# Two block kernel in fp32 pairs: Gh, Gl, the landing tiles and raw declared right behind X in SBUF

**Profile.** How to read it: one execution, slowest core, us unless ns; L and a number is a source line. 1 busy time by engine, 2 the same in 40 slices (tenths; PEclk the granted TensorE clock), 3 DMA queues, 4 the chain that set the end, 5 groups by cost and what they waited for, 6 DMA issues and landing times.

```text
span 2775.7 us, 34822 instructions
## 1 busy us (share of the span) xinstructions
PE 2635.2 (95%) x14522; PEld 2154.8 (78%) x14522; DVE 1471.1 (53%) x2020; ACT 1000.5 (36%) x1326; POOL 109.3 (4%) x118
## 2 busy tenths in 40 slices
PE   5998999998989999989999999899998989899996
PEld 2676888887878888878888888688887877688885
DVE  8967555555453333455555554743336666733335
ACT  3533222223233122255555554322223544422221
POOL 4800000000000000000000000000000000000000
PEclk7998999999999999999999999999999999999998
DMA  5054554432323222222222222123221122132220
GB/s 235 2 212 162 195 198 182 182 122 68 103 87 121 91 91 91 91 84 69 81 71 78 69 69 92 61 98 115 91 91 54 61 90 71 68 121 91 91 91 31
DMA packets 44104, 282.69 MB, mean 102 GB/s; under 512 B 6049, under 2 KB 6433, under 8 KB 17842
## 3 DMA queue, kind: packets, MB, share of 16 engines
q1 hardware_dynamic: 38018, 238.01, 24.2%
q0 software_dynamic: 5936, 42.51, 4.2%
HBM read 278.41 MB, written 2.10 MB: 101 GB/s over the span
## 4 chain that ended last, share of the span: by engine, by line
PE 88%; DVE 9%; ACT 2%; issue 1%; DMA 0%; DVEq 0%; ACTq 0%
PE PS L583 21%; PE PS L584 21%; PE PS L585 21%; PE PS L675 4%; PE PS L677 4%; PE PS L676 4%; PE PS L756 1%; PE PS L696 1%; PE PS L697 1%; PE PS L698 1%; PE PS L744 1%; PE PS L736 1%; PE PS L733 1%; DVE Wl L1905 1%; PE PS L555 1%
## 5 line engine op out<-in xcount | busy, mean ns | idle before, releaser
L583 PE MATMUL PS<-Hl,Wh 128*128 128x512 f32 x1440 | 566.5, 393 | 43.9 <-DVE Hl L1715 23.7
L584 PE MATMUL PS<-Hh,Wl 128*128 128x512 f32 x1440 | 565.4, 393 | 0.0
L585 PE MATMUL PS<-Hh,Wh 128*128 128x512 f32 x1440 | 564.8, 392 | 0.0
L1019 ACT CAST Wh<-raw 128x2048 fp32r<-128x2048 f32 (+2 forms) x164 | 294.7, 1845 | 395.2 <-PE PS L585 380.3
L583 PE MATMUL PS<-Gl,Wh 128*128 128x512 f32 x1120 | 435.8, 389 | 0.0
L585 PE MATMUL PS<-Gh,Wh 128*128 128x512 f32 x1120 | 435.7, 389 | 0.0
L584 PE MATMUL PS<-Gh,Wl 128*128 128x512 f32 x1120 | 435.7, 389 | 0.0
L1382 DVE TENSOR_TENSOR Wl<-raw,Wh 128x2048 fp32r<-128x2048 f32 (+2 forms) x164 | 355.6, 2210 | 71.2 <-ACT Wh L1019 71.1
L583 PEld LDWEIGHTS PS<-Hl,Wh 128*128 128x128 f32 x1440 | 273.8, 190 | 106.7 <-issue 49.5
L584 PEld LDWEIGHTS PS<-Hh,Wl 128*128 128x128 f32 x1440 | 273.7, 190 | 57.0
L585 PEld LDWEIGHTS PS<-Hh,Wh 128*128 128x128 f32 x1440 | 273.5, 190 | 57.1
(11 more groups left out here) (393 smaller groups left out, 3491.1 us busy)
## 6 DMA issues: line engine op xcount, KB each, us to landing
raw<-wstream SPq DMA_DIRECT2D x152, 1024.0 KB, 5.6
raw<-wstream SPq DMA_DIRECT2D x64, 768.0 KB, 4.4
adab<-adaw POOLq DMA_DIRECT2D x40, 1024.0 KB, 6.3
raw<-wstream SPq DMA_DIRECT2D x20, 512.0 KB, 4.3
raw<-adap SPq DMA_DIRECT2D x4, 1024.0 KB, 9.8
ada_land<-adap SPq DMA_DIRECT2D x4, 1024.0 KB, 19.2
X<-xT SPq DMA_DIRECT2D x1, 2048.0 KB, 7.8
XU<-xU SPq DMA_DIRECT2D x1, 2048.0 KB, 14.5
```

What stands on the lines that cost most here:

```text
L583: mm(o, Wh[:, s, c0:c0 + P], xl[:, k, :], start=k == 0, stop=False)
L584: mm(o, Wl[:, s, c0:c0 + P], xh[:, k, :], start=False, stop=False)
L585: last = mm(o, Wh[:, s, c0:c0 + P], xh[:, k, :], start=False, stop=k == kt - 1)
L1019: nc.scalar.copy(w_high(p, h, widths[h]), raw[:, h, 0:widths[h]]).then_inc(split_h, 1)
```

**Old kernel.**

| | us |
|---|---|
| time, median of 3 runs | 2777.45 (2774.26 to 2777.49) |
| time of the profiled execution | 2777.45 |
| its span in the profile | 2775.7 |
| PE busy | 2635.2 (95%) |
| DVE busy | 1471.1 (53%) |
| ACT busy | 1000.5 (36%) |
| POOL busy | 109.3 (4%) |
| mean granted TensorE clock | 0.973 of full |

**Computes.**

```python
def first_block(x, c, ...):
    c_act = jax.nn.silu(c)
    for i in range(DEPTH):
        mods = c_act @ w_ada[i] + b_ada[i]
        sh1, sc1, g1, sh2, sc2, g2 = [m[:, None, :] for m in jnp.split(mods, 6, axis=-1)]
        h = modulate(rms_norm(x, norm1_g[i]), sh1, sc1)
        mix = s5_mixer(h, ...) if i % 2 == 0 else short_conv_mixer(h, ...)
        x = x + g1 * mix
        h = modulate(rms_norm(x, norm2_g[i]), sh2, sc2)
        x = x + g2 * swiglu(h, w_ffn_in[i], w_ffn_out[i])
    return rms_norm(x, final_g)

def second_block(x, ...):
    for i in range(DEPTH):
        y = dilated_attention_mixer(x, ...) if i % 2 == 0 else hgrn2_mixer(x, ...)
        x = layer_norm(DEEPNORM_ALPHA * x + y, ln_mix_g[i], ln_mix_b[i])
        y = squared_relu_mlp(x, ffn_w_up[i], ffn_w_down[i])
        x = layer_norm(DEEPNORM_ALPHA * x + y, ln_ffn_g[i], ln_ffn_b[i])
    return x
```

**Modification.** The declarations of ada_land, Gh, Gl and raw move up, from behind Rn to right behind X. Tiles get their SBUF addresses in the order of declaration. So these tiles change places with cst, MODS, NRM, AM, LNP, CW, HG, LB, S5D, sq and Rn. ada_land still lies on the bytes that Gh and Gl get next. No instruction, size, semaphore or order of issue is edited.

```diff
         X = sb("X", [P, KT, T])
+        land = ExitStack()
+        ada_land = [sb("ada_land" + str(i), [P, HALF], c=land) for i in range(4)]
+        land.close()
+        Gh = sb("Gh", [P, KT, T], F32R)
+        Gl = sb("Gl", [P, KT, T], F32R)
+        raw = sb("raw", [P, 2, HALF])
         cst = sb("cst", [P, 3 * P + 4])
         ident, ones_d, ones_h = cst[:, 0:P], cst[:, P:2 * P], cst[:, 2 * P:3 * P]
         MODS = sb("MODS", [P, 96])
...
         sq = sb("sq", [P, 2, T])
         Rn = sb("Rn", [P, T])
-        land = ExitStack()
-        ada_land = [sb("ada_land" + str(i), [P, HALF], c=land) for i in range(4)]
-        land.close()
-        Gh = sb("Gh", [P, KT, T], F32R)
-        Gl = sb("Gl", [P, KT, T], F32R)
-        raw = sb("raw", [P, 2, HALF])
         PS = ctx.enter_context(nc.psum_tensor("PS", [P, 8, 512], F32))
```

**Outcome.** Slower: a run takes 0.9% more time than it did.

The kernel after the change takes 2801.72 us, the median of four runs (2800.05 to 2803.1); before it took 2777.38 us, the median of four too. The ratio is 1.009, with a 95% interval of 1.0073 to 1.0107. So a change that moves addresses alone costs 24 us.

A forecast was written before the change was run, and what follows sets the result against it. The prediction took TensorE to bound the kernel where the moved tiles are read; with no instructions, waits or bytes changed, its terms summed to 0 us on the path, perhaps 1 us either way, giving 2776.5 us, range 2767 to 2784.

The forecast's parts named there:

- Instructions, waits, bytes and order stay: Whole kernel: only addresses move, with instructions removed 0, waits removed 0, bytes moved 0, and no newly overlapping tiles.
- TensorE bounds the kernel where the moved tiles are read: Matmuls on Gh and Gl: no idle time before them, and the chain that ended last is 88% PE.
- The moving operand is read as the same contiguous 2 KB rows, so the same pace: Matmuls on Gh and Gl: expected to stay at 227 ns each, three in 0.68 us from start to start.
- It would end slower if the new start made the moving reads dearer, by 1%, 2785 us: 3,360 matmuls on Gh and Gl, 1% of 227 ns more each: 7.6 us; slower by over 0.2% had chance 0.12.
- The casts from raw, its loads and the first 50 us are off the path: Casts wait for PE, loads land in 5.0 us median, the first 50 us run through DVE arithmetic: little effect.

The follow-up runs named there:

- run 231: Not a run label: "run" is a verb here, and 231 is a step in ns with a rest of 224 bytes, as in the kernel after the change, 2801.72 us.

**Why the prediction was wrong.**

**The main cause.** The change slowed 3,552 matmuls, all those that stream Gh or Gl, from 226.7 to 233.3 ns from start to start. 3,552 times 6.6 ns are 23.4 us. The traces, matched instruction by instruction, give these matmuls 22.7 of the 24 us by which the span grew. They slowed because Gh and Gl no longer lay a multiple of 512 bytes away from the weight tiles that serve as their stationary operands: the distance from Gh to Wh was 81,920 bytes, which is 160 times 512, and became 90,848, which leaves 224 over. Four further kernels show that it is this distance and not the place of the tiles or the start of either one:

- With 224 bytes of small tiles put ahead of Gh and the rest of the change kept, the distance was 90,624, 177 times 512. The kernel took 2778.2 us against 2778.3 for the kernel before in the same session, and the steps were 226.7 ns again.
- With Gh and Gl left where they were before the change and Hh, Hl and the weights moved up together by 32 bytes, the matmuls on Gh and Gl slowed to 233.3 ns and those on Hh and Hl did not: 2802.2 us.
- With the weights and what lies behind them moved up by 32 bytes, and Gh, Gl, Hh and Hl left in place, all wide matmuls slowed, to 233.3 ns where they follow one another without a gap, and the kernel took 2832.8 us.
- With Gh, Gl, raw, sq and Rn 32 bytes below their old places, far from X, the kernel took 2801.5 us, as much as after the change.

**"Instructions, waits, bytes and order stay": right.** The profile after has the same 34,822 instructions, and DVE and ACT busy times within 1 us of before.

**"TensorE bounds the kernel where the moved tiles are read": right, and it was the reason to look harder.** The chain that ended last was 88% PE before the change and 89% after. Where matmuls follow one another without idle time, nearly every nanosecond of a longer step reached the end of the kernel. PE busy grew by 23.1 us and the span by 24.2 us.

**"The moving operand is read as the same contiguous 2 KB rows, so the same pace": this step failed.** It put the cost on the path at 0 us, give or take 1, and these matmuls alone cost 22.7 us more. It was argued from the shape of one operand, and a step in this kernel was not set by that operand alone. A difference of 256 columns between the wide and the narrow matmuls made 226.7 - 120.0 = 106.7 ns, which is 0.417 ns a column, one column a cycle at the full clock of 2.4 GHz (the granted clock was 1.00 of full from 620 to 622 us, before and after). If a step is its columns at that rate plus a fixed part, an estimate from these two widths, then 512 columns made 213.3 ns and 13.3 ns were something else. By this estimate the other part moved with the placement: 13.3 ns with a distance that is a multiple of 512, 20.0 ns after the change, 15.8 ns in the mean with a distance that leaves 192 over, and about 10 ns in narrow matmuls once the weights that they stream lay 32 bytes past a multiple of 512 above their stationary activation tile.

In the timeline each weight load runs beside a matmul, not between two. This row of the kernel after is the load for the matmul on Gh and Wh, issued as the one on Gh and Wl starts:

```profile
620.65 0.39 PE L584 MATMUL PS<-Gh,Wl 128*128 128x512 f32 x1
620.65 0.19 PEld L585 LDWEIGHTS PS<-Gh,Wh 128*128 128x128 f32 x1
```

Two streams of reads from the same partitions thus run at once, 512 bytes of weights and 2,048 bytes of activations per partition. That their relative address decides when they get in each other's way is an explanation that no run contradicts; a stall of a read was not seen as such, so this last link is argued and not shown. The mean duration of a weight load on Gh did not change with the placement (187 ns after, 188 ns before), so the mean duration of a load does not show it either.

The Trainium skill, in SBUF — State Buffer, section "Who interferes with whom", gives TensorE two read ports, one for the moving operand and one for weight loads, and calls them independent; by that, the distance between the two tiles should not change the pace. The runs here differ, with 226.7 and 233.3 ns for the same instructions, and the measurement decides. The Trainium skill, in TensorE: Matmul & The Clock Gate, section "Back-to-back issue gap", says that in a stream of weight loads and matmuls the spacing is set by both operations. These traces agree so far that the weight operand bears on the spacing: moving the weights by 32 bytes, with the streamed tiles in place, lengthened the step by 6.6 ns.

**"It would end slower if the new start made the moving reads dearer, by 1%, 2785 us": the right kind of cause at a third of its size.** The step became 2.9% longer. The price of 1% was an assumption, since no row before the change held a second placement. The count of 3,360 matmuls left out 192 on Gh and Gl in smaller groups, which is a small error. The forecast of 2776.5 us lay 1 us under the time before without a term for it, and the range ended at 2784 us, just under the forecast's own slower case. And the reason that this case named, the start of Gh and Gl, is only half of it. The same start of Gh, 41,824, gave 226.7 ns with Wh at 123,744 and 233.3 ns with Wh at 123,776.

**"The casts from raw, its loads and the first 50 us are off the path": right.** With the change the largest cast group took 1904 ns each (1909 before; the shorter casts took 1476 ns for three quarters of the elements, so the durations go by the count roughly), the large loads landed in 5.6 us at the median as before, and the first 162 us, up to the first matmul on Gh or Gl, grew by 1.8 us. That stretch was 0.5 to 2.2 us longer in the profiles of all six further kernels as well, 0.8 us in the one with the 224 bytes of small tiles ahead of Gh, whose time is that of before. So the 1.8 us are not shown to be a cost of the change, and no run isolated what they are.

**What stays open.** Distances with a rest of 0 after multiples of 512 bytes were fast, and those with 32, 128 and 224 were slow by 6.4 to 6.7 ns, while 192 was slow by 2.4 ns; why 192 costs less is open. A rest of 256 was not tried, so the period may be 512 or 256 bytes. No wide matmul was tried with a distance just short of a multiple, by 32 bytes, where the narrow ones gained about 3 ns each. The tiles behind the weights moved with them in each run that moved the weights; the wide matmuls read none of these tiles, but their part was not tested by itself.

**What to carry to other kernels.**

A diff that only reorders declarations is not free when matmuls run back to back: it can move the operands against one another, and with thousands of matmuls on the path a few nanoseconds each were the whole effect here. Compute the byte addresses of moving and stationary tiles before and after, and compare their distance modulo 512 bytes (a period of 256 was not ruled out); here a spacer of 224 bytes, made of tiles that were needed anyway, was worth 24 us. In the profile, look for a group of matmuls whose mean moved while its count, its clock and its idle time did not, and then measure it from start to start.

**What the runs showed of the hardware.**

- In fp32r matmuls of 128x128 weights and 512 columns, back to back and each with its own weight load, the step from start to start was 226.7 ns or 233.3 ns for the same instructions, by the relative address of weight tile and moving tile. With both moved up together by 32 bytes the step stayed at 226.7 ns.
- A shift of the weights by 32 bytes brought the whole 6.6 ns on wide matmuls, and took about 3 ns off narrow ones in which weights and activations change roles (120 to 117 ns).
- The steps show a pattern when slow: with a rest of 224 bytes they run 231, 235, 233, 234 ns and so on, with 128 bytes they alternate between 229 and 238 ns, with 32 bytes mostly between 232 and 235 ns, with 192 bytes they repeat 226, 229, 232 ns over the three matmuls of a product. When fast, nearly all are 226 or 227 ns.
- Moving raw by 8,928 bytes, from an odd to an even multiple of 32, left its large transfers at 5.6 us from issue to landing, and changed the casts that read it by 5 ns in 1,909 (ScalarE) and the subtractions by 1 ns in 2,288 (VectorE).
